# An eight-pair weight ring for the experts, and a router whose weights are stationary

## What was changed

The ring gets two more pairs, in buffers 6 to 9 of `big`; expert and pair are numbered round in turns of four experts, with loops unrolled by four. The two new pairs take the first two of expert 1, requested after the memory attention. What lay in these buffers moves: the final gain to `wide_row`, the output bias to buffer 2, the second block's gain `g_post` and the attention bias are read after the experts. The router's product has `w_router` stationary and the tokens moving; ScalarE adds the bias and TensorE turns the result back. Filler behind it is cut from four banks to one. ScalarE requests the next expert's bias row in place of SyncE. TensorE and ScalarE read the overflow flag in or ahead of the first expert in place of behind the last.

```diff
         def pair_slots(j):
+            if j >= PER:
+                return big[:, 2 * SLOT * (j - 3):2 * SLOT * (j - 2)]
             return ring[:, 2 * SLOT * j:2 * SLOT * (j + 1)]
+        PAIRS, TURN = 8, 4
...
+            load_pair(0, 0, 2)
+            sp.wait_ge(s_o_done, 4)
+            for j in range(2):
+                load_pair(1, 1, j)
             for j in range(2):
                 sp.wait_ge(s_w_rest, NPRE - PRE_SLOTS + 2 * j + 2)
-                load_pair(0, j)
+                load_pair(0, 0, j)
             sp.wait_ge(s_ring_used, NPRE)
...
-                    sp.wait_ge(s_ring_used, e * PER + (NPRE + j - PER + 1))
-                    load_pair(e, j)
-                    if j == 0:
-
-                        load_bias(e)
+                    sp.wait_ge(s_ring_used, t * (PER * TURN) + (NPRE + PER * u + j - PAIRS + 1))
+                    load_pair(e, u, j)
...
-                mm(PS[:, 0, c], ones[0:1, :], b_router[0:1, :], start=h == 0, stop=False)
-                for k in range(KT):
-                    t = mm(PS[:, 0, c], HT[:, k, 128 * h:128 * h + 128], w_router[:, k, :], start=False,
-                           stop=h == 1 and k == KT - 1)
+            for k in range(KT):
+                t = mm(PS[0:N_EXP, 0, 0:S], w_router[:, k, :], HT[:, k, :], start=k == 0, stop=k == KT - 1)
             t.then_inc(s_logits_done, 1)
-            stay_busy(7, 11)
+            pe.wait_ge(s_logits_T, 1)
+            for h in range(TH):
+                t = transpose(PS[:, 0, S + N_EXP * h:S + N_EXP * h + N_EXP], lgT[0:N_EXP, 128 * h:128 * h + 128],
+                              ident[0:N_EXP, 0:N_EXP])
+            t.then_inc(s_logits_done, 1)
+            stay_busy(7, 8)
...
+                    pe.wait_ge(s_flag_ready, 1)
+                    over.append(pe.value_load(flag[0:1, 0:1], min_val=0, max_val=1))
...
             scatter().then_inc(s_scattered, 1)
-            pe.wait_ge(s_flag_ready, 1)
-            over = pe.value_load(flag[0:1, 0:1], min_val=0, max_val=1)
-            with pe.If(over > 0):
+            with pe.If(over[0] > 0):
...
+                if not last:
+                    act.dma_start(b1_rows[0:33:32, :], b1[bass.ds(e + 1, 1), :].rearrange("a (b n) -> (a b) n", b=2))\
+                       .then_inc(s_b1_loaded, 16)
...
-            pool.wait_ge(s_o_done, 4)
+            pool.wait_ge(s_ring_used, MOE_END)
             for b in range(2):
                 pool.dma_start(bias[:, :, b, :], bias_view(255 - 128 * b)).then_inc(s_bias_read, 16)
```

More of the change, by code:

```diff
@@ L116, in two_blocks @@
         cst_at = nc.sbuf_base - 4 * C_COLS
-        w_pool = sb("w_pool_sb", [128, 512])
-        scale_bc = sb("scale_bc", [128, 512])
+        wide_row = sb("wide_row", [128, 1024])
+        w_pool, scale_bc = wide_row[:, 0:512], wide_row[:, 512:]
         mu_keep = sb("mu_keep", [128, 16])
@@ L122, in two_blocks @@
         w_router = sb("w_router_sb", [128, KT, N_EXP])
-        b_router = sb("b_router_sb", [1, N_EXP])
+        b_router = sb("b_router_sb", [N_EXP, 1])
         stat = sb("stat", [128, 96])
@@ L201, in two_blocks @@
         x_e = buf(5, 1024, 1536)
-        b2_all, gT = buf(6, 0, 1024), buf(6, 1024, 1280)
+        b2_all, gT = buf(2, 0, 1024), buf(2, 1024, 1280)
         b1_rows = C("inv_count")
         frow = buf(2, 0, 512)
-        g_final, g_post = buf(8, 0, 1024), buf(8, 1024, 2048)
+        lgT = buf(2, 1280, 1536)
+        g_final, g_post = wide_row[:, :], buf(8, 1024, 2048)
         bias = buf(9).rearrange("p (h b s) -> p h b s", h=HEADS, b=2)
@@ L299, in two_blocks @@
         s_late_loaded = sem("s_late_loaded")
-        s_rbias_ready = sem("s_rbias_ready")
+        s_logits_T = sem("s_logits_T")
         s_frow_done = sem("s_frow_done")
@@ L382, in two_blocks @@
         s_p_exp = sem("s_p_exp")
-        s_g_loaded = sem("s_g_loaded")
+        s_pair7_loaded = sem("s_pair7_loaded")
         s_top_ready = sem("s_top_ready")
@@ L440, in pair_slots, with pair_of_expert @@
         def pair_slots(j):
+            if j >= PER:
+                return big[:, 2 * SLOT * (j - 3):2 * SLOT * (j - 2)]
             return ring[:, 2 * SLOT * j:2 * SLOT * (j + 1)]
+        PAIRS, TURN = 8, 4
+        s_pair_loaded = [s_slot_loaded[i] for i in (0, 2, 4, 6, 8, 10, 5)] + [s_pair7_loaded]
+        PAIR_LOADS = PER * N_EXP // PAIRS
+        assert PER * TURN % PAIRS == 0 and N_EXP % TURN == 0
+        def pair_of_expert(u, j):
+            r = PER * u + j
+            return r % PAIRS, r // PAIRS
         def pre_loads(sl):
@@ L448, in loads_before, with pair_turn @@
         def loads_before(sl):
-            return pre_loads(sl) + (N_EXP if sl % 2 == 0 else 0)
-        def pair_loads(j):
-            return pre_loads(2 * j)
+            return pre_loads(1 if sl == 5 else sl) + (PAIR_LOADS if sl % 2 == 0 else 0)
+        s_post_loaded = {3: s_slot_loaded[3], 4: s_slot_loaded[4], 5: s_slot_loaded[1], 10: s_slot_loaded[10]}
+        def pair_turn(t, p, n):
+            return t * (16 * PER * TURN // PAIRS) + 16 * ((pre_loads(2 * p) if p < PER else 0) + n + 1)
         POST_ORDER = [n for n in range(len(POST)) if n not in (29, 30, 31)]
@@ L507, in down_rows, with load_pair, load_expert @@
                 return w2[bass.ds(e, 1), 512 * (j - 4):512 * (j - 4) + 512, :].rearrange("a (p i) n -> p (a i n)", i=4)
[L509 to L514, removed]
+            def load_pair(e, u, j):
+                p = pair_of_expert(u, j)[0]
+                sp.dma_start(pair_slots(p), up_rows(e, j) if j < 4 else down_rows(e, j)).then_inc(s_pair_loaded[p], 16)
             sp.wait_ge(s_pooled_ready, 4)
-            load_bias(0)
+            sp.dma_start(b1_rows[0:33:32, :], b1[0:1, :].rearrange("a (b n) -> (a b) n", b=2)).then_inc(s_b1_loaded, 16)
             sp.wait_ge(s_ring_used, C_OUT)
-            load_pair(0, 2)
+            load_pair(0, 0, 2)
+            sp.wait_ge(s_o_done, 4)
+            for j in range(2):
+                load_pair(1, 1, j)
             for j in range(2):
                 sp.wait_ge(s_w_rest, NPRE - PRE_SLOTS + 2 * j + 2)
-                load_pair(0, j)
+                load_pair(0, 0, j)
             sp.wait_ge(s_ring_used, NPRE)
             for j in range(3, PER):
-                load_pair(0, j)
-            with sp.Fori(1, N_EXP) as e:
-                for j in range(PER):
-                    sp.wait_ge(s_ring_used, e * PER + (NPRE + j - PER + 1))
-                    load_pair(e, j)
-                    if j == 0:
-                        load_bias(e)
+                load_pair(0, 0, j)
+            def load_expert(t, u, skip=0):
+                e = t * TURN + u
+                for j in range(skip, PER):
+                    sp.wait_ge(s_ring_used, t * (PER * TURN) + (NPRE + PER * u + j - PAIRS + 1))
+                    load_pair(e, u, j)
+            load_expert(0, 1, PAIRS - PER)
+            for u in range(2, TURN):
+                load_expert(0, u)
+            with sp.Fori(1, N_EXP // TURN) as t:
+                for u in range(TURN):
+                    load_expert(t, u)
             sp.wait_ge(s_flag_ready, 1)
@@ L550, in _ @@
                 if n < 2:
-                    sp.wait_ge(s_ring_used, MOE_END - PER + sl // 2 + 1)
+                    sp.wait_ge(s_ring_used, MOE_END - PAIRS + sl // 2 + 1)
                 elif n in (30, 31):
@@ L559, in _ @@
                     sp.wait_ge(s_w_rest, NPRE + last + 1)
-                sp.dma_start(view(sl, w), w).then_inc(s_slot_loaded[sl], 16)
+                sp.dma_start(view(sl, w), w).then_inc(s_post_loaded[sl], 16)
             for h in range(TH):
@@ L582, in post_chunk @@
                 sl, loads = post_slot(n)
-                pe.wait_ge(s_slot_loaded[sl], 16 * loads)
+                pe.wait_ge(s_post_loaded[sl], 16 * loads)
                 return view(sl, POST[n])
@@ L734, in _ @@
             pe.wait_ge(s_pooled_ready, 4)
-            pe.wait_ge(s_small_loaded, 16 * 6)
+            pe.wait_ge(s_small_loaded, 16 * 7)
             for h in range(TH):
@@ L742, in _ @@
             pe.wait_ge(s_pool_scaled, 2)
-            pe.wait_ge(s_rbias_ready, 16)
             mm(PS[0:HEADS, 3, :], rbias[0:33, :], C("bias_sel")[0:33, :], start=True, stop=True).then_inc(s_frow_done, 1)
@@ L792, in _ @@
             pe.wait_ge(s_norm_T, 2)
+            for k in range(KT):
+                t = mm(PS[0:N_EXP, 0, 0:S], w_router[:, k, :], HT[:, k, :], start=k == 0, stop=k == KT - 1)
+            t.then_inc(s_logits_done, 1)
+            pe.wait_ge(s_logits_T, 1)
             for h in range(TH):
-                c = slice(N_EXP * h, N_EXP * h + N_EXP)
-                mm(PS[:, 0, c], ones[0:1, :], b_router[0:1, :], start=h == 0, stop=False)
-                for k in range(KT):
-                    t = mm(PS[:, 0, c], HT[:, k, 128 * h:128 * h + 128], w_router[:, k, :], start=False,
-                           stop=h == 1 and k == KT - 1)
+                t = transpose(PS[:, 0, S + N_EXP * h:S + N_EXP * h + N_EXP], lgT[0:N_EXP, 128 * h:128 * h + 128],
```

(73 more changed lines are left out.)

## What the kernel has to compute

```python
def moe_ffn(h, w_router, b_router, w1, b1, w2, b2):
    logits = (hf @ w_router + b_router).astype(jnp.float32)
    top_val, top_idx = lax.top_k(logits, TOP_K)          # 4 of 32
    gates = jax.nn.softmax(top_val, axis=-1)
...
    def expert_block(args):
        e, tok, g = args
        xb = hf[tok]
        gu = xb @ w1[e] + b1[e]                          # 1024 -> 2048
        gate = jnp.minimum(gu[:, :D_FF], SWIGLU_LIMIT)
        up = jnp.clip(gu[:, D_FF:], -SWIGLU_LIMIT, SWIGLU_LIMIT)
        act = (up + 1.0) * gate * jax.nn.sigmoid(SWIGLU_ALPHA * gate)
        return (act @ w2[e] + b2[e]) * g[:, None]        # 1024 -> 1024
```

## Baseline

| what | us |
|---|---|
| time, median of 3 (lowest, highest) | 1568.28 (1566.31, 1568.8) |
| the profiled execution | 1570.86, span 1569.1 |
| last product of the memory attention (L782) ends | 216.09 |
| first expert's up products (L843) begin | 262.85 |
| last expert's fourth up pair has landed | 1183.03 |
| idle of L843, the up products, before data came | 41.6 in all |

### One profiled run, no edit

The page is one execution under the profiler, slowest core; times in us unless marked ns, Lnnn a source line. Parts: engine busy times, 40 slices in busy tenths (PEclk is TensorE's granted clock), DMA queues, the critical chain, the costliest instruction groups (busy, mean ns, idle before and its releaser), DMA issues.

```text
span 1569.1 us, 21299 instructions
## 1 busy us (share of the span) xinstructions
PE 1467.0 (93%) x9017; PEld 806.6 (51%) x9017; DVE 464.8 (30%) x669; ACT 386.5 (25%) x532; POOL 95.0 (6%) x78
## 2 busy tenths in 40 slices
PE   6999899999999999999999999999998989899997
PEld 5897886333333333333333332333334988888776
DVE  4474442111111111111111111111113466843465
ACT  5554432111111111111111111111113464411033
POOL 1230000000000000000000000000000022452000
PEclk9999998999999999999999999999999989999999
DMA  8545637999999999999999999999994434321332
GB/s 324 181 137 129 220 106 273 396 428 428 428 428 428 430 428 428 428 428 428 428 428 428 430 428 428 428 428 428 429 427 158 157 112 135 108 82 56 109 124 92
DMA packets 49124, 483.15 MB, mean 308 GB/s; under 512 B 5104, under 2 KB 6640, under 8 KB 23344
## 3 DMA queue, kind: packets, MB, share of 16 engines
q1 hardware_dynamic: 46336, 474.76, 74.0%
q0 software_dynamic: 1840, 6.05, 1.9%
q10 hardware_dynamic: 896, 1.57, 0.3%
HBM read 479.22 MB, written 3.15 MB: 307 GB/s over the span
## 4 chain that ended last, share of the span: by engine, by line
PE 47%; DMA 44%; DVE 4%; ACT 3%; issue 1%; POOL 0%; SPq 0%; ACTq 0%; DVEq 0%; POOLq 0%
DMA ring<-in_w_expert_in_dram 41%; PE PS L843 12%; PE PS L627 4%; PE PS L628 4%; PE PS L629 4%; PE PS L862 3%; PE PS L1107 3%; PE PS L633 2%; PE PS L635 2%; PE PS L634 2%; DMA ring<-in_w_mem_q_dram 2%; PE PS L1066 2%; DMA big<-in_mem_dram 1%; PE PS L598 1%; PE PS L819 1%
## 5 line engine op out<-in xcount | busy, mean ns | idle before, releaser
L843 PE MATMUL PS<-ring,big 128*64 128x512 f32 x2048 | 458.6, 598 | 41.6 <-DMA ring<-in_w_expert_in_dram 41.6
L843 PEld LDWEIGHTS PS<-ring,big 128*64 128x64 f32 x2048 | 140.1, 137 | 358.3 <-issue 273.2
L1953 DVE TENSOR_SCALAR big<-PS 128x512 f32<-128x512 f32 x32 | 22.1, 691 | 717.4 <-PE PS L843 717.4
L862 PE MATMUL PS<-ring,big 128*64 128x512 f32 x1024 | 226.8, 595 | 0.2 <-ACT big L1474 0.2
L1465 ACT ACTIVATE big<-big 128x512 f32<-128x512 f32 x32 | 20.1, 629 | 495.8 <-DVE big L1953 495.8
L862 PEld LDWEIGHTS PS<-ring,big 128*64 128x64 f32 x1024 | 70.7, 137 | 132.1 <-issue 127.9
L627 PE MATMUL PS<-uT_high,w_high 128*128 128x256 f32 x360 | 107.5, 299 | 11.1 <-POOL w_rest L1684 5.4
L628 PE MATMUL PS<-uT_rest,w_high 128*128 128x256 f32 x360 | 103.5, 288 | 0.0
L629 PE MATMUL PS<-uT_high,w_rest 128*128 128x256 f32 x360 | 102.9, 286 | 0.0
L1315 ACT ACTIVATE w_high<-ring 128x1024 fp32r<-128x1024 f32 x65 | 68.5, 1058 | 135.3 <-PE PS L629 112.0
L1765 DVE TENSOR_TENSOR w_rest<-ring,w_high 128x2048 fp32r<-128x2048 f32 x28 | 65.3, 2335 | 67.5 <-ACT w_high L1306 67.5
(11 more groups left out here) (384 smaller groups left out, 1870.8 us busy)
## 6 DMA issues: line engine op xcount, KB each, us to landing
ring<-in_w_expert_in_dram SPq DMA_DIRECT2D x128, 2048.0 KB, 25.0
ring<-in_w_expert_out_dram SPq DMA_DIRECT2D x64, 2048.0 KB, 21.5
ring<-in_w_in_dram SPq DMA_DIRECT2D x32, 1024.0 KB, 5.2
ring<-in_w_mem_kv_dram SPq DMA_DIRECT2D x8, 1024.0 KB, 5.2
ring<-in_w_out_dram SPq DMA_DIRECT2D x8, 1024.0 KB, 5.0
ring<-in_w_mem_q_dram SPq DMA_DIRECT2D x4, 1024.0 KB, 26.2
ring<-in_w_mem_o_dram SPq DMA_DIRECT2D x4, 1024.0 KB, 9.0
ring<-in_w_ple_gate_dram SPq DMA_DIRECT2D x4, 1024.0 KB, 4.8
```

The lines of the kernel that those rows point to most:

```text
L843: t = mm(PS[CAP * c:CAP * c + CAP, 2 + b, :], xT_e[:, 2 * (j % 2) + i, j // 2, :], w[:, i, D * b + 512 * c:D * b + 512 * c + 512], start=F ...
L862: t = mm(PS[CAP * c:CAP * c + CAP, 0, :], actT[:, i, n, :], w[:, i, 512 * c:512 * c + 512], start=n + i == 0, stop=n + i == 4)
```

## Timing with the edit

The edit saved 0.95% of the run time.

The changed kernel takes 1553.41 us (median of 4 runs, 1552.27 to 1555.82) where the kernel before takes 1568.54: ratio 0.9905, 95% interval 0.9892 to 0.9917. That is 15.1 us faster. The profiled execution took 1553.51 us, with a span of 1551.7 in place of 1569.1. The spans lie 17.4 us apart, 2.3 more than the medians, since the profiled execution of the kernel before, 1570.86 us, was a slow one of its kind.

What follows compares the result with a forecast made beforehand. The prediction took the DMA weight stream to set the pace through the experts. Minus 9.8 for the ring, minus 2 for the router and minus 2 for the flag gave minus 13.8, so 1554.5 us, range 1549 to 1561.

Steps and rivals of the forecast that it cites:

- The main cause: Expert weight stream: two extra pairs fetched while DMA was mostly idle near 216 to 231 us take 9.8 us off its end.
- The router: Before the first expert: shorter filler frees about 2.3 us, logits a net 0.3; counted as minus 2 against a lower clock.
- the step about the filler: Behind the router: TensorE is in filler until 254.99 though the mask is done at 252.66; shorter filler frees about 2.3 us.
- less filler would lower it: At the router: the clock, already 0.79, may fall with less filler, so the gain there was counted as minus 2.
- The flag: Behind the experts: with the flag read early, TensorE's filler ends before the normed rows are there, minus 2 us.
- What was to stay hidden: The bias rows on ScalarE's queue and the late attention bias should stay hidden; no time was counted for them.
- The way to the slower side: First expert: clock stays at half level, its 32 us come near 60, stream stalls, about 1582 us; chance of slower 0.04.

Runs made afterwards that it cites:

- the ring alone: The changed kernel with the router as before (11 filler products) and the flag read behind the last expert: 1560.72 us beside 1566.42 for the kernel before, ratio 0.9965.

## Looking back

### Why the prediction was right

The forecast was 1554.5 us, 13.8 less than before; measured were 1553.41, 15.1 less. The main cause was named rightly. One step failed, another gained for a reason other than the one given, and that the sum came within 1.3 us is in part luck.

**The main cause is the two pairs of expert weights fetched before the experts begin.** The prediction said that the weight stream sets the pace, that the ring is full when the first expert starts, and that two more 2 MB pairs at 4.9 us each, fetched while DMA was mostly idle, come off the stream's end: 9.8 us. From the first request after the first used pair (the restart of the stream) to the landing of the last expert's fourth up pair, the kernel before takes 915.1 us and the changed one 903.6, 11.5 less. With the ring kept at eight pairs, but the two extra pairs requested only after the first used one, that stretch is 912.3 us and the kernel takes 1565.46 us, beside 1567.70 for the kernel before. So early fetching is worth 8.7 us of the stretch, and depth without it 2.8 in these traces. The prediction had no term for the second. It depends on the execution: in the first expert, when the ring is full again, the stream of the kernel before stood still for 2.5 us, after a granted clock of 0.72 from 280 to 286 us; in a second trace with six pairs (the kernel before with the flag read early) the clock was 1.00 there, the stream stood still for 0.8 us, and the stretch is 913.7. Against that trace depth is worth 1.4 us and the ring in all 10.0, close to the 9.8 forecast. What depth is worth here also holds the bias rows' move to ScalarE, which no kernel tried apart.

**Depth does not raise the rate.** DMA moved 428 GB/s from 400 to 1100 us with six pairs and with eight. In the chain of waits one up pair of the last expert takes 25.78 us to land with six pairs and 34.74 with eight: what is requested earlier only waits longer in the queue. The Trainium skill, "DMA: Bandwidth & Descriptors", section "Where 436 GB/s comes from", puts the ceiling of the ports into SBUF at 435.2 GB/s and says that a transfer from HBM is bound before that, at about 358; the 428 measured here, on one core, keep under the first figure and exceed the second.

**The router: the step about the filler failed.** The prediction took 2.3 us for a shorter filler, since TensorE was in filler until 254.99 us though the mask was done at 252.66. With 11 filler products put back in place of 8 the changed kernel takes 1552.96 us: no loss. In the kernel before the filler was long because it ran at half clock, not because of its number: the same 22 records took 4.85 us in the kernel before and 2.72 at full clock. The clock moved against the forecast, which feared that less filler would lower it: from 250 to 252 us it was 1.00 in the four traces with the new router product and 0.50 in the four with the old one. In these traces the first up products begin 43.4 to 44.1 us after the memory attention's last product with the new form and 44.8 to 47.0 with the old one. But in three of the four new ones the clock then falls in the first expert (0.50 to 0.84 from 262 to 266 us), and up to the restart the two groups overlap: 47.3 to 50.4 us and 48.5 to 53.4. With the old router and its 11 products in the changed kernel the median is 1553.63 us, which is no measurable difference. The 2.85 us by which the changed kernel's trace restarts its stream earlier are therefore not shown to be the router's.

**The flag: the right sign, for another reason, and a size that depends on the rest of the change.** The prediction said that TensorE loses 2.37 us reading the overflow flag and that its filler then outlasts the norm: 2 us. The traces give 2.45 between landing and first transposes, 30.1 to 27.6 us. Of the wait 0.9 us went (2.37 to 1.44), and 1.5 came from the filler, whose 64 products took 8.93 us while the clock was 0.54 to 0.61 from 1204 to 1208 us, and 7.41 at 1.00. The read itself takes 0.48 us. Most of the wait is TensorE's jump over the second pass, 3.42 us in the kernel before and 3.36 in the changed one. With the flag known, it begins together with the last scatter in place of 0.9 us behind its beginning, and the scatter hides more of it.

In the kernel before, the early read alone gives 27.7 us in that stretch but a ratio of 0.9995 (0.9976 to 1.0015). In the changed kernel the late read costs 8.1 us: 1561.50. So the ring with late read and old router gains only 5.7 us, 1560.72 beside 1566.42, and the ring with early read and old router about 14, 1553.63 beside 1567.70. The early read secures the ring's gain more than it adds one of its own.

Why the late read costs more in the new kernel can be read from the traces. In the two kernels with ring and late read the jump takes 5.99 and 5.77 us, in the other six 3.3 to 3.8. In all eight, one 16 KB packet of the DMA queue named "instruction" passes during the jump, and the filler begins 1.5 to 1.6 us after its end. In the six it starts 0.9 to 1.0 us after the jump begins, in the two 3.6 and 3.3 us. The change moved the read of the attention bias to this time. In the four kernels with the ring and the early read the instruction packet starts 0.5 to 0.6 us ahead of the first bias packet; in the two with the late read the bias packets start 0.6 us after the jump begins and come first. The kernel before, with the late read but the bias read elsewhere, has the short jump. That the bias read delays the jump is what this order says; no kernel moved that read alone, so no run of its own shows it. Of the 5.0 us by which the stretch is longer (32.7 in place of 27.6) the longer jump is 2.6, its later beginning 0.9, and the filler at half clock 1.5; the rest of the 8.1 lies elsewhere and is not explained.

**Where the luck lies.** The forecast added 9.8, 2 and 2 us. By the runs the router with its filler is worth nothing measurable, and the ring with the early flag read about 14 where 11.8 had been counted. The shortfall of the one term was made up by the others.

**What was to stay hidden stayed hidden, as long as the flag was read early.** The attention bias, now requested at 1185.55 us, lands a median of 6.0 us after its requests, and VectorE comes to it after 1298 us. Among TensorE's waits in the changed kernel there is none for the bias rows that ScalarE now requests.

**The way to the slower side did not come.** The clock did fall at the first expert in several executions, but only for some microseconds. The worst trace restarts its stream 5.4 us later than the changed kernel's, not 28.

### What to carry to other kernels

Where a long stream is bound by DMA, count what is fetched before it starts: here a deeper ring paid about one transfer for each buffer that was filled in idle time ahead of it (8.7 us for two), and 1.4 to 2.8 us beside that, since more depth did not raise the rate. Before a filler is blamed for its length, read the granted clock beside it. Before a wait is charged to the instruction at its head, look at what else the engine did in it: here a jump. A part that is worth little alone in the old kernel can guard a gain in the new one, so undo parts from the changed kernel as well as trying them alone.

### What the runs showed of the hardware

The executions of one kernel spread by up to 12 us (1563.53 to 1575.78 for the kernel before with the flag read early, 1554.95 to 1566.82 with the ring alone) without any change in the program. Part of that is likely the clock: between the eight traces, one of each kernel, the stream's restart differs by up to 5.9 us (264.60 to 270.54), and the two ends are a kernel whose granted clock stayed at 1.00 from 250 to 268 us and one where it was 0.50 in much of that stretch. The Trainium skill, "TensorE: Matmul & The Clock Gate", section "What's actually happening", says that the clock is either 1.2 or 2.4 GHz and nothing between; the windows of these two traces agree, 0.50 and 0.50 in the one, 1.00 and 1.00 in the other. Values between, as the 0.79 of the kernel before from 240 to 256 us, are means of a stretch that holds both: 1.00 from 240 to 245 us and 0.50 from 250 to 254.

Between the last scatter and its filler TensorE jumps over the second pass, which is not run. It stood idle there for 1.4 to 1.8 us where the flag had been read in the first expert, and for 2.4 to 4.9 us where it was read right ahead of the jump, though the read itself took 0.48 us in all three traces with the late read. The jump took 3.3 to 3.8 us in six traces and 5.8 to 6.0 in the two where the packets of another read came ahead of the 16 KB packet of the instruction queue; the next product began 1.5 to 1.6 us after that packet's end in all eight.
